# Output norm by tile in the second mixer, turns between the halves of a projection in the last

## The diff under test

In the first and second mixer, the output projection goes tile by tile (both slabs for tile 0, then both for tile 1), and the sum and norm after it follow that order. In the second mixer, the square and sum, the root and the scaling are made for each tile, PE turns and projects tile 0 before it turns tile 1, and the weight of the norm, now a column with one value per partition, is multiplied in as the turned banks are copied out. In the last mixer the turn of block i-1 stands between the two halves of block i, the taps begin when the first half is in, and the last collecting product precedes the last turn. The plan of banks follows the new order.

```diff
+            def project_tiles(name, *tiles):
+
+                for tile in tiles:
+                    for half in range(2):
+                        if tile == 0:
+                            slab_in(K[name][half])
+                        project([U[name][2 * tile + half]], K[name][half], 512, lambda k, _: tokens(k, tile))
...
             turned("turn.even_out")
-            for i, idx in enumerate(K["even_out"]):
-                slab_in(idx)
-                project(U["even_out"][2 * i:2 * i + 2], idx, 512, tokens)
+            project_tiles("even_out", 0, 1)
...
-            pe.wait_ge(sem("diff_o"), 1)
-            turn("turn.odd_out", od_o)
-            turned("turn.odd_out")
-            for i, idx in enumerate(K["odd_out"]):
-                slab_in(idx)
-                project(U["odd_out"][2 * i:2 * i + 2], idx, 512, tokens)
+            for tile in range(NT):
+                pe.wait_ge(sem("diff_o"), tile + 1)
+                for j in (2 * tile, 2 * tile + 1):
+                    u = U["turn.odd_out"][j]
+                    claim(u)
+                    for i in range(4):
+                        k = 4 * (j % 2) + i
+                        last = nc.tensor.transpose(banks[u.bank][:, i * P:(i + 1) * P], od_o[:, tile, k * P:(k + 1) * P],
+                                                   ident)
+                    tell(last, u)
+                for u in U["turn.odd_out"][2 * tile:2 * tile + 2]:
+                    drained(pe, u)
+                project_tiles("odd_out", tile)
...
             for i in range(2, 6):
-                for j in range(2):
-                    hyena_in(i, j)
+                hyena_in(i, 0)
                 hyena_turn(i - 1)
+                hyena_in(i, 1)
                 if i == 4:
                     collect(U["mods1"][1], MODS1[1])
+            collect(U["mods1"][2], MODS1[2])
             hyena_turn(5)
-            collect(U["mods1"][2], MODS1[2])
...
-            root(P, 16)
-            turn("turn.odd_out", xT3)
+            for t in range(NT):
+                gs = slice(8 * t, 8 * t + 8)
+                act.wait_ge(sem("diff_squares"), t + 1)
+                act_fn(s_std[:, gs], s_sum[:, gs], ACT.Sqrt, bias=eps_col, scale=1.0 / P).then_inc(sem("diff_std"), 1)
+            act.wait_ge(sem("subln_ready"), 1)
+            for j in (1, 3):
+                u = U["turn.odd_out"][j]
+                copy_out(u, xT3[:, 4:8, (j // 2) * P:(j // 2 + 1) * P],
+                         banks[u.bank][:, :].rearrange("p (k s) -> p k s", k=4), ACT.Copy, scale=col("subln"))
...
             for i in range(2, 6):
-                for j in range(2):
-                    z_in(i, j)
+                z_in(i, 0)
                 x_out(i - 1)
+                z_in(i, 1)
...
                 for j, u in enumerate(U[name]):
-                    t, half = j % 2, slice((j // 2) * 512, (j // 2 + 1) * 512)
+                    t, half = j // 2, slice((j % 2) * 512, (j % 2 + 1) * 512)
                     dst = h3[:, t, half]
                     full(dve, u)
                     drain(v.tensor_tensor(dst, dst, banks[u.bank][:, :], ALU.add), u)
-                    if j >= 2:
+                    if j % 2:
                         norm_tile(t, tile_ready(), h, u_buf, g, by_eight=True)
...
-            link(group_norm(od_o_flat, 16, P, u_buf, row("subln")))
-            tell(v.tensor_copy(stat[:, 165:166], od_o_flat[:, 0:1]), "diff_o")
-            turn("turn.odd_out", xT3)
+            by_head = [x.rearrange("p t (g n) -> p t g n", g=8) for x in (od_o, u3)]
+            for t in range(NT):
+                o4, o_squared = by_head[0][:, t], by_head[1][:, t]
+                link(v.tensor_tensor(o_squared, o4, o4, ALU.mult))
+                tell(v.tensor_reduce(s_sum[:, 8 * t:8 * t + 8], o_squared, AX_X, ALU.add), "diff_squares")
+            for t in range(NT):
+                o4, gs = by_head[0][:, t], slice(8 * t, 8 * t + 8)
+                dve.wait_ge(sem("diff_std"), t + 1)
+                link(v.reciprocal(s_inv[:, gs], s_std[:, gs]))
+                tell(v.tensor_tensor(o4, o4, over(s_inv[:, gs], [P, 8, P], 2), ALU.mult), "diff_o")
+            for j in (0, 2):
+                u = U["turn.odd_out"][j]
+                full(dve, u)
+                drain(v.tensor_scalar(xT3[:, 0:4, (j // 2) * P:(j // 2 + 1) * P],
+                                      banks[u.bank][:, :].rearrange("p (k s) -> p k s", k=4), col("subln"), None,
+                                      ALU.mult), u)
...
-                for u in U["hyena_in"][2 * i:2 * i + 2]:
-                    drained(dve, u)
                 if i:
                     full(dve, U["hyena_turn"][2 * i - 1])
                 for c in range(4):
+                    if c % 2 == 0:
+                        drained(dve, U["hyena_in"][2 * i + c // 2])
                     ct = 4 * HYENA_ORDER[i] + c
```

More of the change, by code:

```diff
@@ L66 @@
 COL_PARTS = [("lb0", 4), ("lb1", 4), ("conv_w", 72), ("conv_b", 24), ("filt_b", 3), ("filt_freq", 3),
-             ("c", 8), ("c_ctx", 8), ("not_first", 1)]
+             ("c", 8), ("c_ctx", 8), ("not_first", 1), ("subln", 1)]
 GAINS = ["mix0", "ffn0", "mix1", "ffn1", "n1_0", "n2_0", "n1_1", "n2_1", "final"]
@@ L174, in by_tile, with slab_of @@
         self.take(name, 4)
+        self.slab_of(name)
+    def slab_of(self, name):
         for half in range(2):
@@ L238, in make_plan @@
     p.take("turn.even_out", 4)
-    p.stream("even_out", 2, 2)
+    p.by_tile("even_out")
     p.take("turn.ffn0", 4)
@@ L248, in make_plan @@
     p.heads("diff", 8, 2)
-    p.take("turn.odd_out", 4)
-    p.stream("odd_out", 2, 2)
+    for tile in range(2):
+        p.take("turn.odd_out", 2)
+        p.take("odd_out", 2)
+    p.slab_of("odd_out")
     p.take("turn.ffn1", 4)
@@ L296, in make_plan @@
         for j in range(2):
+            if i > 1 and j == 1:
+                p.take("hyena_turn", 2)
             p.take("hyena_in")
@@ L306, in make_plan @@
             p.take("filter_inv")
-        if i > 0:
+        if i == 1:
             p.take("hyena_turn", 2)
-        if i == 1:
             p.collect("mods1", MODS1[0])
@@ L315, in make_plan @@
             p.collect("mods1", MODS1[1])
+    p.collect("mods1", MODS1[2])
     p.take("hyena_turn", 2)
-    p.collect("mods1", MODS1[2])
     for n in range(2):
@@ L1481, in _ @@
             turned("turn.a_out")
-            project_tiles("a_out")
+            project_tiles("a_out", 0, 1)
             def out_part(layer, j, half, tile, w_high, w_low):
@@ L1671, in _ @@
             turned("turn.hyena_out")
-            project_tiles("hyena_out")
+            project_tiles("hyena_out", 0, 1)
             turn("turn.n2_1", u3, 8)
@@ L1705, in tile_stats, with copy_out @@
                     act_fn(s_std[:, n], s_sum[:, n], ACT.Sqrt, bias=eps_col, scale=1.0 / D).then_inc(std_ready, 1)
-            def copy_out(u, dst, src, func=ACT.Copy):
+            def copy_out(u, dst, src, func=ACT.Copy, scale=1.0):
                 full(act, u)
-                act_fn(dst, src, func).then_inc(bank_drained[u.bank], 1)
+                act_fn(dst, src, func, scale=scale).then_inc(bank_drained[u.bank], 1)
             def turn(name, dst):
@@ L2764, in _ @@
             link(v.tensor_scalar(row("diff_q"), row("diff_q"), 0.125, None, ALU.mult))
-            link(v.tensor_scalar(row("subln"), row("subln"), 1.0 - LAMBDA_INIT, None, ALU.mult))
+            tell(v.tensor_scalar(col("subln"), col("subln"), 1.0 - LAMBDA_INIT, None, ALU.mult), "subln_ready")
             for i, (x, g) in enumerate(((od_q, "diff_q"), (od_k, "diff_k"))):
@@ L3078, in lay_out @@
         per_partition(a["hgrn_lb_logits"], 8), per_partition(a["h_conv_w_2"], 72), per_partition(a["h_conv_b_2"], 24),
-        filt, per_partition(a["c_2"], 8), per_partition(a["c_ctx_2"], 8), not_first], 1)
+        filt, per_partition(a["c_2"], 8), per_partition(a["c_ctx_2"], 8), not_first,
+        a["diff_subln"].reshape(P, 1)], 1)
     d["positions"] = np.ascontiguousarray(a["positions"].reshape(NT, P).T)
```

## The computation

```python
def rms_norm(x, gain):
    y = x * lax.rsqrt(jnp.mean(jnp.square(x), axis=-1, keepdims=True) + EPS)
    return y * gain

# second mixer, behind its 8 heads of width 128
o = rms_norm(o, subln) * (1.0 - lambda_init)      # over each head; subln has 128 elements
mix = o.reshape(B, S, 1024) @ odd_w_out           # 1024 x 1024
h = h + mix                                       # then the norm ahead of the experts

# last mixer (Hyena)
z = short_conv(h @ w_in, conv_w, conv_b)          # 1024 x 3072, then 3 taps along the tokens
x1, x2, v = jnp.split(z, 3, axis=-1)
y = v
for n, gate in enumerate((x1, x2)):
    y = gate * bidir_long_conv(y, hf[:, n], hb[:, n], skip[n])
return y @ w_out
```

## Where the time went without the edit

| | before |
|---|---|
| time, median of three | 2497.47 us |
| profiled execution, time | 2503.42 us |
| profiled execution, span | 2501.6 us |
| PE busy | 2353.1 us (94%) |
| DVE busy | 1884.0 us (75%) |
| ACT busy | 1359.9 us (54%) |
| HBM, mean | 241 GB/s |
| chain that ended last | PE 54%, DVE 20%, issue 13%, ACT 9%, DMA 2% |

### One profiled run, no edit

The page is one execution under the profiler, slowest core; times in us unless marked ns, Lnnn a source line. Parts: engine busy times, 40 slices in busy tenths (PEclk is TensorE's granted clock), DMA queues, the critical chain, the costliest instruction groups (busy, mean ns, idle before and its releaser), DMA issues.

```text
span 2501.6 us, 29914 instructions
## 1 busy us (share of the span) xinstructions
PE 2353.1 (94%) x11078; PEld 1732.6 (69%) x11078; DVE 1884.0 (75%) x2285; ACT 1359.9 (54%) x1497; POOL 20.5 (1%) x39
## 2 busy tenths in 40 slices
PE   7998999999997987999999998999989999988998
PEld 6556877777775465777777776456578865844987
DVE  2746999999997454999999998877467856564665
ACT  3235988898885142888888986126423312102332
POOL 0000000000000000000000000100000000000000
PEclk9998999999998988999999999999999999998999
DMA  9313988988886311788899888652156742532460
GB/s 330 114 68 146 375 355 365 379 358 354 354 366 255 134 68 67 322 362 357 357 370 380 359 358 334 208 184 103 68 195 242 278 151 101 200 136 76 165 240 18
DMA packets 115417, 603.67 MB, mean 241 GB/s; under 512 B 5208, under 2 KB 8352, under 8 KB 90556
## 3 DMA queue, kind: packets, MB, share of 16 engines
q1 hardware_dynamic: 111536, 588.83, 60.6%
q0 software_dynamic: 3792, 13.62, 1.6%
HBM read 601.38 MB, written 1.05 MB: 241 GB/s over the span
## 4 chain that ended last, share of the span: by engine, by line
PE 54%; DVE 20%; issue 13%; ACT 9%; DMA 2%; DVEq 1%; SPq 0%; ACTq 0%
PE bank L950 11%; DVE slab_parts L2640 8%; ACT high L1865 6%; PE bank L1260 4%; PE bank L1582 3%; PE bank L1212 3%; PE bank L1076 3%; PE bank L1239 3%; PE bank L1201 2%; PE bank L1511 2%; PE bank L1513 2%; PE bank L1512 2%; PE bank L1492 2%; PE bank L1494 2%; PE bank L994 2%
## 5 line engine op out<-in xcount | busy, mean ns | idle before, releaser
L2640 DVE TENSOR_TENSOR slab_parts<-ring,high 128x2048 fp32r<-128x2048 f32 x384 | 862.1, 2287 | 39.2 <-ACT high L1865 34.7
L1865 ACT ACTIVATE high<-ring 128x2048 fp32r<-128x2048 f32 x384 | 728.5, 1914 | 43.3 <-PE bank L1212 35.6
L1709 ACT ACTIVATE arena<-bank 128x512 f32<-128x512 f32 (+4 forms) x174 | 95.6, 587 | 401.5 <-PE bank L1582 90.3
L1212 PE MATMUL bank<-high,xT_parts 128*128 128x512 f32 x1024 | 294.3, 409 | 18.0 <-DVE slab_parts L2640 14.1
L1212 PE MATMUL bank<-slab_parts,xT_parts 128*128 128x512 f32 x1024 | 279.2, 394 | 0.0
L950 PE MATMUL bank<-ring,xT 128*128 128x512 f32 (+3 forms) x576 | 239.8, 578 | 9.1 <-ACT xT L1709 4.1
L1212 PEld LDWEIGHTS bank<-high,xT_parts 128*128 128x128 f32 x1024 | 184.5, 190 | 78.6 <-DVE slab_parts L2640 38.5
L1212 PEld LDWEIGHTS bank<-slab_parts,xT_parts 128*128 128x128 f32 x1024 | 194.0, 189 | 45.6
L1871 ACT ACTIVATE arena<-bank 64x512 f32<-64x512 f32 (+2 forms) x352 | 184.8, 534 | 62.4 <-PE bank L1239 52.1
L950 PEld LDWEIGHTS bank<-ring,xT 128*128 128x128 f32 x576 | 111.1, 194 | 135.4 <-issue 124.7
L2307 DVE TENSOR_TENSOR slab_parts<-ring,high 128x2048 fp32r<-128x2048 f32 x64 | 145.7, 2290 | 60.1 <-ACT high L1729 59.6
(11 more groups left out here) (373 smaller groups left out, 3536.1 us busy)
## 6 DMA issues: line engine op xcount, KB each, us to landing
ring<-in_moe_w_gate SPq DMA_DIRECT2D x64, 2048.0 KB, 8.6
ring<-in_moe_w_up SPq DMA_DIRECT2D x64, 2048.0 KB, 9.2
ring<-in_moe_w_down SPq DMA_DIRECT2D x64, 2048.0 KB, 9.0
ring<-in_mlp_w SPq DMA_DIRECT2D x32, 2048.0 KB, 12.8
ring<-in_w_mod SPq DMA_DIRECT2D x24, 2048.0 KB, 8.8
ring<-in_even_w_in SPq DMA_DIRECT2D x7, 2048.0 KB, 21.6
ring<-in_odd_w_in SPq DMA_DIRECT2D x6, 2048.0 KB, 10.5
ring<-in_h_w_in SPq DMA_DIRECT2D x6, 2048.0 KB, 8.1
```

The source lines that it names most:

```text
L1212: last = mm(dst[:, :], seated2[:, 4 * half + k, e], part_[:, k, :], start=(half == a == k == 0), stop=(half == a == 1 and k == 3))
L1865: act_fn(hi, weight_half(layer, name, half), ACT.Copy).then_inc(sem(f"high{layer}"), 1)
L2640: v.tensor_tensor(low, w, hi.bitcast(F32), ALU.subtract).then_inc(sem(f"low{layer}"), 1)
```

## On the chip

New time over old: 0.9978, so close to no change.

The change makes the kernel a little faster: 2494.19 us (2490.03 to 2500.03, ten runs) against 2498.82 us (2496.94 to 2503.64, ten runs), a ratio of 0.9978 with a 95% interval of 0.9968 to 0.9988. That is some 5.5 us, between 3 and 8. The ratios in this document are those on record for each comparison, which need not equal the quotient of the two medians given beside them. One execution differs from the next by several microseconds, so the parts of this are read from stretches of the traces.

The account below looks back on a forecast made before the run. PE was taken to set the pace, losing time in two gaps waiting for DVE. Second mixer 3.2 us plus last mixer about 4 made 7.2, less half a microsecond: 2490.8 us, between 2486.5 and 2496.

Parts of the forecast that it names:

- forecast about 4 us: Last mixer: the fifth turn moves ahead of the last half and the collecting product fills part of the wait; net about 4 us.
- The terms put down for the way from the last product to the transforms: Last mixer: 0.9 us copy, 3.1 half the convolution, 1.0 to 2.0 turn, 1.1 its drain, against about 11.2.
- forecast 3.2 us: Second mixer: first product some 5.2 us earlier, less the second tile's turn and copy between the projections; net 3.2 us.
- 5.2 were forecast: Second mixer: about 3.5 us less ahead of the first turn, and 1.7 for only half the turns preceding the first product.
- 2.0 were forecast: Second mixer, between the projections: 1.04 us for the second tile's eight turns and about 1.0 us until its copy is in.
- half a microsecond was taken off for both mixers: Second and last mixer: after such gaps PE turned at half pace, and first products may fall into that stretch; half a microsecond off.
- forecast nothing: First mixer: no gain, as its last sum waits for PE's last product in either order, with DVE 0.90 us idle before it.
- The feared stall: Last mixer: the turn between halves waits every step for an unfinished convolution, four stalls of 3 us, some 2502 us; slower 6%.

## Review

### Why the prediction was right or wrong

The forecast was 2490.8 us, between 2486.5 and 2496, most likely within 0.3%. The kernel took 2494.19 us, 0.22% below the one before (interval 0.12% to 0.32%). A saving of 6.7 us was forecast, and some 5.5 were measured. That the sum came so near is in part luck: in the traces the second mixer gave 1.8 us less than its term, and the last mixer gave 1.2 us more in its stretch and lost 1.6 behind it.

**Main cause.** The gain comes from the last mixer. With its new order alone (the turn between the halves of a block, the collecting product ahead of the last turn) the kernel took 0.9982 of the time of the kernel before (0.9969 to 0.9994); with the first and second mixer's parts alone it took 0.9999 (0.9988 to 1.0010). In the traces the tail of the last projection, from the first product of the last block of channels to the Fourier transforms, falls from 26.20 to 20.97 us.

**Last mixer: forecast about 4 us, measured 5.23 in its stretch.** The mechanism was right: half of the last convolution is done before PE ends its product, and the collecting product (four matmuls that need nothing of that convolution) fills part of the wait. The terms put down for the way from the last product to the transforms were 6.1 to 7.1 us against 11.2 before, which is 4.1 to 5.1, and the forecast took the lower end. The term behind that is the last turn, the transposes of the last block: 1.0 to 2.0 us were allowed, and it took 1.09, since after a wait of 2.16 us instead of 6.30 the clock was still full. With the collecting product put back behind the turn, the wait was 3.99 us, the turn took 1.97, and the stretch was 23.33 us. What the forecast missed is that 1.61 us go again before the last MLP: PE's clock falls earlier in twelve matmuls that weren't changed, which took 7.86 us instead of 6.26, and stays low for 13.6 us instead of 10.2. In these two traces the last mixer's net is 3.6 us. Four of the five traces with this order in the last mixer have 108.4 us there, but the one in which identity matmuls filled most of PE's wait in the second mixer has 103.54, so the loss is not fixed by the code.

**Second mixer: forecast 3.2 us, measured 1.39.** The first product did start 5.30 us earlier, where 5.2 were forecast, and the turn and copy between the projections cost 1.86 us, where 2.0 were forecast. The term that failed is the clock: half a microsecond was taken off for both mixers, and it cost 1.95 us in this one. After PE's wait of 7.42 us the clock stood at 0.50, and with only eight turns (transposes of 128x128) ahead of the products, it was the products that ran slow: 15.81 us for 32 matmuls, where half of the 27.71 us that 64 took before is 13.86. The low time itself also grew. With eight turns, then a short wait, then products, it lasted 6.5 to 6.9 us from PE's restart in four traces; with sixteen turns in a row 3.0 to 3.6 in three. Why is not shown. With identity matmuls filling the wait almost to its end, the same 32 took 14.00 us and the stretch from the norm's first square to the router 45.91 us instead of 48.68. With both tiles turned first, it was 46.47 us, so under the low clock the split cost more there than it hid.

The Trainium skill's page "TensorE: Matmul & The Clock Gate", section "What's actually happening", says that "the default state is throttled, and activity releases the throttle". The trace agrees here: 0.50 granted after 7.42 us of waiting and 1.00 in the later products of the same tile. In the twelve matmuls ahead of the last projection the measurement differs: PE was busy throughout, and the clock fell to a mean of 0.68.

**First mixer: forecast nothing, measured nothing.** From the first to the last of its four sums it is 20.57 us in both traces, and the expert stage behind it takes 584.89 us before and 584.97 after.

**The feared stall.** The way to end slower was that every turn between the halves would wait for a convolution. None did: in the changed kernel's steady steps the turns follow the first half's product without idle time. The second half of a convolution ends about 4 us after its product, while the next half keeps PE busy for 7.

**What stays open.** The two profiled spans differ by 9.3 us, and the stretches above explain 5.0. Another 2.4 us lie ahead of the first mixer's sums (they begin at 180.68 instead of 183.05), and 3.4 us between the first experts' last product and the second mixer's norm, where nothing was changed; 1.3 us go the other way between the second router and the last block of channels. The 3.4 us go with the clock: in the heads ahead of that norm the mean granted clock was 0.79 before (892.5 to 932.7) and 0.91 after (890.2 to 927.0). That stretch is 144.5 us in the kernel before and with the second mixer's part alone, and 140.6 to 141.2 in the six kernels with the last mixer's part. But in two of these six, the one with that part alone and the one with both tiles turned first, the experts ahead of it took 587.8 us instead of 584.9, so up to the norm they had won less than 0.5 us. Why the clock falls in other places is not known; the measured ratios don't contain this in full.

### What to carry to other kernels

A long wait of the matrix engine also costs part of what the engine does next, at half clock. Here it paid to run all sixteen turns ahead of the first products (46.47 us against 48.68): the low clock then ended sooner, and within the turns. Moving a short independent product into the wait pays twice if it keeps the clock up, as the collecting product did (2.36 us for a product of 1.90). Splitting a turn by tile to start earlier has to be weighed against the gap that it opens later and the clock at which the first products run: 5.3 us at the start became 1.39 at the end, with 1.86 lost to the one and 1.95 to the other.

### What the hardware showed that was not expected

The clock fell while PE was busy without a gap. In twelve matmuls whose operand has 24 rows, PE was busy 7.80 of 7.80 us, and the mean granted clock was 0.68; in the run with identity matmuls through most of PE's wait in the second mixer, the same twelve took 5.41 us at 1.00, and the 64 products after them 27.70 instead of 29.69. The instructions there were the same, so the loss differs with when the clock falls and how long it stays low, not with the code.

A short filler is worth little if it ends early: sixteen identity matmuls in the second mixer's wait ended at 1.00, and 3.66 us without work later the turn ran at 0.50, while after 2.16 us in the last mixer the turn still ran at full pace.

Transposes alone were followed by the full clock: in the kernel before, PE ran nothing but turns from 943.07 to 946.45, and the granted clock was 0.50 up to 946.0 and 0.99 from 946.0 to 947.4.
